# Reading the rows of a weight stream as runs of 4 KB with a gap behind each

## What was changed

Loads of more than 4 KB a row are read as runs of 4 KB. In DRAM the runs of a row follow one another, each with its own 512 unused bytes; in `w` they lie together as before. Loads whose rows have 4 KB or less keep their layout. The host lays out `stream` to match.

```diff
+RUN = 2 * HALF
+
+
+def run_cols(lo, hi):
+    return min(hi - lo, RUN)
+
+
+DRAM_AT = [sum(P * (hi - lo) // run_cols(lo, hi) * (run_cols(lo, hi) + GAP) for lo, hi in zip(CUTS[:n], CUTS[1:]))
+           for n in range(len(CUTS))]
...
-                at = place(lo)
-                first = P * (lo + GAP * CUTS.index(lo))
-                rows_of = a["stream"][first:first + P * (hi - lo + GAP)].rearrange("(p n) -> p n", p=P)
-                return sp.dma_start(w[:, at:at + hi - lo], rows_of[:, 0:hi - lo])
+                at, n = place(lo), run_cols(lo, hi)
+                first = DRAM_AT[CUTS.index(lo)]
+                runs = a["stream"][first:first + P * (hi - lo) // n * (n + GAP)].rearrange("(p b n) -> p b n", p=P, n=n + GAP)
+                return sp.dma_start(w[:, at:at + hi - lo].rearrange("p (b n) -> p b n", n=n), runs[:, :, 0:n])
...
-    "stream": (P * (CUTS[-1] + GAP * (len(CUTS) - 1)),),
+    "stream": (DRAM_AT[-1],),
...
-        "stream": np.concatenate([np.pad(columns[:, lo:hi], ((0, 0), (0, GAP))).reshape(-1) for lo, hi in zip(CUTS, CUTS[1:])]),
+        "stream": np.concatenate([np.pad(columns[:, lo:hi].reshape(P, -1, run_cols(lo, hi)),
+                                         ((0, 0), (0, 0), (0, GAP))).reshape(-1) for lo, hi in zip(CUTS, CUTS[1:])]),
```

## The program it belongs to

```python
def swiglu(h, w_in, w_out):
    gate, up = jnp.split(h @ w_in, 2, axis=-1)
    return (jax.nn.silu(gate) * up) @ w_out
...
        for l in range(DEPTH):
            x = x + 0.5 * swiglu(rmsnorm(x, norm_g[l, 0]), ffn_w_in[l, 0], ffn_w_out[l, 0])
            h = rmsnorm(x, norm_g[l, 1])
            # even layer: conv_heads_mixer, odd layer: pool_mixer
            ...
            x = x + m
            x = x + 0.5 * swiglu(rmsnorm(x, norm_g[l, 2]), ffn_w_in[l, 1], ffn_w_out[l, 1])
        y = rmsnorm(x, final_norm_g)
```

## Baseline

| | before |
|---|---|
| median of 3 runs | 468.72 us (468.25 to 469.56) |
| the profiled execution's own time | 470.87 us |
| its span on the slowest core | 468.9 us |
| spans of the 8 cores | 466.1 to 468.9 us |
| PE busy | 371.9 us (79%) |
| ScalarE, VectorE busy | 68.4 us, 62.2 us |
| SyncE's queue: bytes, share of 16 DMA engines | 154.95 MB, 97.1% |
| rate over the span | 333 GB/s |
| the chain that ended last | DMA of `w` 43%, PE 36%, SyncE's queue 8% |

### One profiled run, no edit

How to read it: one execution, slowest core, us unless ns; L and a number is a source line. 1 busy time by engine, 2 the same in 40 slices (tenths; PEclk the granted TensorE clock), 3 DMA queues, 4 the chain that set the end, 5 groups by cost and what they waited for, 6 DMA issues and landing times.

```text
span 468.9 us, 5899 instructions; the slowest of 8 cores (466.1 to 468.9 us)
## 1 busy us (share of the span) xinstructions
PE 371.9 (79%) x2346; PEld 188.5 (40%) x2346; DVE 62.2 (13%) x199; ACT 68.4 (15%) x187; POOL 15.0 (3%) x26
## 2 busy tenths in 40 slices
PE   3888988999996699997767668767776689666785
PEld 3622335899992343332222222223222433223344
DVE  1300100110258911000000100000000210000001
ACT  2100000200276242011110100000200120000201
POOL 1000000000033300000000000000000000000000
PEclk9999999999998769999998989888988699989999
DMA  8999999999999999999999999999999999999993
GB/s 239 326 341 342 335 345 340 335 341 347 341 345 333 344 350 342 342 338 333 347 330 340 344 351 337 345 347 335 345 345 344 342 338 341 344 351 326 331 336 142
DMA packets 13538, 156.13 MB, mean 333 GB/s; under 512 B 1548, under 2 KB 2444, under 8 KB 4552
## 3 DMA queue, kind: packets, MB, share of 16 engines
q1 hardware_dynamic: 13004, 154.95, 97.1%
q10 hardware_dynamic: 508, 0.80, 0.6%
HBM read 154.85 MB, written 0.91 MB: 332 GB/s over the span
## 4 chain that ended last, share of the span: by engine, by line
DMA 43%; PE 36%; SPq 8%; issue 4%; DVE 3%; ACT 2%; another core or an unknown queue 2%; DVEq 0%; ACTq 0%
DMA w_sb<-stream 43%; PE psum L743 15%; PE psum L715 8%; SPq L392 8%; PE psum L688 6%; ACT hidden_room_sb L553 2%; DVE taps_sum_sb L1076 1%; PE psum L903 1%; PE psum L935 1%; PE psum L663 1%; PE psum L729 0%; DVE taps_sum_sb L1071 0%; PE psum L925 0%; PE psum L812 0%
## 5 line engine op out<-in xcount | busy, mean ns | idle before, releaser
L743 PE MATMUL psum<-w_sb,norm_room_sb 128*64 128x512 f32 (+2 forms) x640 | 143.4, 593 | 38.1 <-DMA w_sb<-stream 32.5
L743 PEld LDWEIGHTS psum<-w_sb,norm_room_sb 128*64 128x64 f32 x640 | 49.5, 146 | 123.4 <-issue 119.2
L743 PE MATMUL psum<-w_sb,hidden_room_sb 128*64 128x512 f32 x176 | 45.4, 658 | 18.6 <-DMA w_sb<-stream 18.6
L688 PE MATMUL psum<-w_sb,norm_room_sb 128*32 128x512 f32 (+1 forms) x576 | 53.8, 522 | 7.2 <-DMA w_sb<-stream 7.2
L715 PE MATMUL psum<-hidden_room_sb,w_sb 128*128 128x96 f32 x352 | 39.7, 275 | 0.0
L715 PEld LDWEIGHTS psum<-hidden_room_sb,w_sb 128*128 128x128 f32 x352 | 39.5, 192 | 0.4 <-issue 0.4
L688 PEld LDWEIGHTS psum<-w_sb,norm_room_sb 128*32 128x32 f32 x576 | 20.6, 110 | 39.1 <-issue 36.5
L743 PEld LDWEIGHTS psum<-w_sb,hidden_room_sb 128*64 128x64 f32 x176 | 14.9, 150 | 47.1 <-issue 46.9
L1138 DVE SCALAR_TENSOR_TENSOR w_sb<-psum,r_sb,norm_room_sb 128x512 f32<-128x512 f32 (+1 forms) x9 | 6.4, 706 | 154.3 <-PE psum L743 104.1
L903 PE MATMUL psum<-w_sb,hidden_room_sb 128*64 128x128 f32 (+2 forms) x182 | 22.0, 377 | 5.4 <-DMA w_sb<-stream 5.4
L663 PE MATMUL psum<-x_room_sb,w_sb 128*128 128x96 f32 x96 | 13.3, 301 | 8.3 <-DVE x_room_sb L963 7.2
(11 more groups left out here) (111 smaller groups left out, 146.1 us busy)
## 6 DMA issues: line engine op xcount, KB each, us to landing
w_sb<-stream SPq DMA_DIRECT2D x70, 2048.0 KB, 49.2
w_sb<-stream SPq DMA_DIRECT2D x13, 512.0 KB, 32.0
x_gains_sb<-x_gains ACTq DMA_DIRECT2D x1, 404.0 KB, 5.6
w_sb<-stream SPq DMA_DIRECT2D x1, 256.0 KB, 16.7
w_sb<-stream SPq DMA_DIRECT2D x2, 128.0 KB, 15.2
new_c<-h_c_sb SPq DMA_DIRECT2D x1, 256.0 KB
new_a<-ext_a_sb SPq DMA_DIRECT2D x1, 220.0 KB
par_sb<-par ACTq DMA_DIRECT2D x1, 192.0 KB, 12.5
```

The lines of the kernel that those rows point to most:

```text
L688: mm = pe.matmul(psum[s * GROUP:(s + 1) * GROUP, EARLY_BANK[t] + g, 0:2 * width], xn[:, k, g * GROUP:(g + 1) * GROUP], weights(c, at + 2 * ...
L743: mm = pe.matmul(psum[half_rows(h), b, 0:rhs[h].shape[-1]], lhs[h], rhs[h], start=start, stop=stop)
```

## Expected

The prediction took the stream of weights, bytes over DMA rate, to bound the kernel. To 469 us it added 5 us for the rows and nothing for the queue: 474 us, with 466 to 486 us holding it 8 times in 10.

## Measured

The kernel now needs 3.9% more time.

The changed kernel takes 487.28 us (486.72 to 488.46, 4 runs) where the kernel before takes 469.14 us (468.25 to 469.98, 4 runs): 1.0386 times as long, 95% interval 1.0371 to 1.0402, so 18 us slower. The likeliest case of the prediction was 474 us and its range ended at 486 us.

A forecast was written before the change was run, and what follows sets the result against it.

The forecast's parts named there:

- That the stream's rate sets the time: From 200 to 400 us: DMA engines full at 341 to 342 GB/s, so time is bytes over rate; PE does not bound.
- I give the rows about 40% of it, 5 us: 2 MB loads at the tail's 332 GB/s: 13 us more, of which 5 us for rows, the remainder possibly per-load completion.
- The queue: Issues of the 2 MB loads: queue full by rows, only about two loads in flight, some 12 us of work; adds nothing.
- Spreading the reads better over DRAM, the way to a faster kernel: 2 MB loads: short runs spread engines' reads better over DRAM, 348 GB/s and 461 us; chance of faster 0.22.

## Review

### Why the prediction was wrong

**That the stream's rate sets the time: right.** In the changed kernel the core's 16 DMA engines still show a share of 1.00 from 200 to 400 us, at 332 to 334 GB/s instead of 341 to 342.

**The main cause: the fixed cost of a packet.** A row of 16 KB moves as one packet, four runs of 4 KB as four; the packets in the trace grew from 13,538 to 40,418 on a core, 1,680 more on each engine. At their shortest (the lowest quarter of all packets) 16 KB took 611 ns and 4 KB 159 ns, which is 8.3 ns for each packet beside 0.0368 ns a byte; 1,680 x 8.3 ns = 14 us. With each row read as four packets of 4 KB that have no gap between them in DRAM, the kernel took 484.44 us beside 470.26: 14.2 us. With runs of 8 KB, a third as many new packets, it lost 4.6 us. With rows read whole but 18 KB apart, as far as in the change, it lost nothing (ratio 0.9984, 0.9969 to 0.9999). The Trainium skill, "DMA: Bandwidth & Descriptors", section "Why small descriptors are slow (HBM only)", tells of a fixed overhead of about 3 cycles in each packet, 27% for one of 256 bytes. In that example of the Trainium skill a cycle moves 32 bytes, which at the 27.2 GB/s measured here takes 1.2 ns, so 3 cycles are an estimated 3.5 ns. The traces agree that there is a fixed cost for each packet, but they show 8.3 ns, and the measurement decides: 5% of a 4 KB packet.

**"I give the rows about 40% of it, 5 us": this step failed.** The tail of the kernel before, whose loads of 512 KB already had rows of 4 KB, ran at 332 GB/s instead of 342. Over the 146.8 MB of the 2 MB loads the whole of that loss is 13 us. The prediction put only 40% of it into its sum, because the tail's loads are also shorter and each load has a completion. The packets settle the split. Four loads of 512 KB instead of one of 2 MB have three more completions on each engine, and the record shows a completion as a packet of 4 bytes that takes 9 ns: 27 ns. They have 24 more packets of data: 24 x 8.3 = 200 ns. So seven eighths of what the packets cost belonged to the rows: 11 us by the tail's rate, 14 us by the price of the packets themselves, not 5. The runs measured 14.2 us. The tail was the very experiment, done inside the kernel before, and it was marked down without a number. The packet records of before held the number.

**The engines drifting apart: not foreseen, 3 to 4 us.** The sum treated 16 engines as one. A load lands in 16 parts, one for each engine, and TensorE waits for all of them. Late in the changed kernel the 16 landings of a load spread over 13.9 us, in the kernel before over 5.4 us. With the same packets and no gap between the runs the spread was 4.4 us and the time 3 to 4 us less (ratio 1.0308 instead of 1.0369 and 1.0386 in two measurements). On the core that ended last, the stream's last landing came at 478.1 and 478.3 us with the gaps and at 474.2 us without, although the engines there were through earlier in the mean (469.6 and 470.7 against 471.8 us). So the microseconds beyond 14 lie in the distance of the last engine from the others, and the number of packets does not make it. The gaps inside the rows are the likely cause, and with 256 and 1,024 bytes the spread was 9.4 and 10.7 us; but the kernel without gaps also read the pieces of a row in reverse order, which no run tried alone. Rows of 16 KB with 2 KB behind them (5.6 us) and runs of 8 KB with 512 bytes (6.2 us) stayed near the spread of before. Why the last engine falls behind stays open. Together with the 14 us of the packets this is the measured loss of 18 us.

**The queue: right in what it was worth, wrong in size.** The forecast took the queue to hold a fixed number of rows, eight loads of 128, and so some two loads of 512. In the changed kernel a load took 30.4 us from issue to landing, of which 6.1 us each is one load's drain: about five. The eight loads of before were no limit of the queue: there SyncE waited for free slots of the ring, and the median issue took 0.33 us. As forecast, the fuller queue cost nothing; the kernel without gaps had the same queue (29.8 us) and lost only what its packets cost.

**Spreading the reads better over DRAM, the way to a faster kernel: no sign.** The mean time in a packet beyond its shortest is 154 ns for 16 KB in four runs and was 153 ns in one.

### What to carry to other kernels

Where a stream keeps the DMA engines full, price a layout by its packets: the count on one engine times the fixed cost, which two sizes of packet in one's own trace give. Here rows that were whole were the faster ones. A stretch of the same kernel that already has the new shape is a measurement; correct it only by what the trace can price. Look at the spread of a load's landings too, on the core that ends last: the last engine ends the load, and a mean rate hides it.

### What the runs showed of the hardware

- The fixed cost of a packet adds to what a packet takes beyond its shortest time: with means 25% above the shortest, 8.3 ns more for each packet came through in full (14.2 us for 1,680).
- The 16 DMA engines drift apart over a kernel: the landings of one load spread over 1 to 2 us at the first load and 5 to 7 us late in the kernel before, and over 13 to 14 us with 4 KB runs and 512 unused bytes behind each. Gaps of 256 and 1,024 bytes gave 9.4 and 10.7 us, no gap 4.4. Which engines, and why, stays open.
- Issues that last as long as a load's drain (6.1 us for 2 MB), and fill 73% of the chain, were the mark of a full queue in front of full engines.
